# Transposes for row scales and forget logits, and a running sum of log gates formed in token rows

### What is the reference?

```python
def rms_norm(x, g):
    y = x32 * lax.rsqrt(jnp.mean(jnp.square(x32), axis=-1, keepdims=True) + RMS_EPS)
    return (y * g)
...
    u = rms_norm(h, g_mix[i])
    z = u @ w_in[i]
    q_a, k_a, v_a, q_b, k_b, v_b, f_b, gate_logits = jnp.split(z, SPLIT_POINTS, axis=-1)
...
def forgetting_attention(q, k, v, f_logit):
    log_f = jax.nn.log_sigmoid(f_logit.astype(jnp.float32))
    c = jnp.cumsum(log_f, axis=1)
...
        s = jnp.einsum('bhqd,bhsd->bhqs', qb, kh).astype(jnp.float32) * scale
        s = s + cq[..., None] - c_k[:, :, None, :]
```

### What does the change do?

The spreading of R8 and the turning of the forget logits become transposes (pe.transpose) in place of float32 products with the identity and with FOLD, which goes. The high and low parts of the logits, 16 columns for each block of tokens, are then added by a reduction on VectorE. This turning moves from after step 6 of the first loop to after step 5. The running sum is formed in token rows by three products, after step 4 of the second loop (it was after step 5); VectorE copies it back to LF40, twice, and eight transposes after step 6 turn it to head rows. The rest of the diff joins or drops semaphores and is left out here.

```diff
-N_CONST = 4 * P + HEADS
+N_CONST = 4 * P
...
-        IDENT, TRIS, TRIN, ONES = (CONST[:, P * i:P * i + P] for i in range(4))
-        FOLD = CONST[:, 4 * P:N_CONST]
+        IDENT, TRIST, TRINT, ONES = (CONST[:, P * i:P * i + P] for i in range(4))
...
+        c_local, c_placed = signal("c_local"), signal("c_placed")
...
                     for t in range(NT):
-                        ins = pe.matmul(PS[:, t // 4, P * (t % 4):P * (t % 4) + P], R8[:, t:t + 1].to_broadcast([P, P]), IDENT,
-                                        start=True, stop=True)
+                        ins = pe.transpose(PS[:, t // 4, P * (t % 4):P * (t % 4) + P], R8[:, t:t + 1].to_broadcast([P, P]), IDENT)
                     ins.then_inc(*r_spread.up())
-                if k == 6:
-
-                    take(0, *log_dve.of("raw"))
+                if k == 5:
+
+                    take(0, *log_dve.of("sum"))
                     on.wait_ge(*f_copied.of())
                     for t in range(NT):
-                        ins = pe.matmul(PS[:, 0, 8 * t:8 * t + 8], FT[0:16, P * t:P * t + P], FOLD[0:16, :], start=True, stop=True)
+                        ins = pe.transpose(PS[:, 0, 16 * t:16 * t + 16], FT[0:16, P * t:P * t + P], IDENT[0:16, 0:16])
                     ins.then_inc(*f_turned.up())
+                if k == 6:
+
                     take(1, *va_copied.of())
                     on.wait_ge(*band_scaled.of("va"))
                     for s in range(3):
@@ -590,17 +592,21 @@
                         ins.then_inc(*k_sum.up(g))
                 if k % 2:
                     ins.then_inc(*w_used.up(CHUNKS["kb"][k // 2]))
-                if k == 5:
+                if k == 4:
 
                     on.wait_ge(*log_dve.of("done"))
                     on.wait_ge(*later.of(0))
                     take(0, *c_masked.of())
                     take(1, *c_masked.of())
+                    tail = 8 * (NT - 1)
+                    pe.matmul(PS[:, 0, 0:tail], TRIST, LF40[:, 0:NT - 1, 0:8], start=True, stop=False)
+                    pe.matmul(PS[:, 0, 0:tail - 8], ONES, SFX[:, 0:NT - 2, 0:8], start=False, stop=True)
+                    pe.matmul(PS[:, 0, tail:tail + 8], TRINT, LF40[:, NT - 1, 0:8], start=True, stop=True).then_inc(*c_local.up())
+                if k == 6:
+
+                    on.wait_ge(*c_placed.of())
                     for t in range(NT):
-                        o = PS[0:40, t // 4, P * (t % 4):P * (t % 4) + P]
-                        ins = pe.matmul(o, LF40[:, t, :], TRIN if t == NT - 1 else TRIS, start=True, stop=(t >= NT - 2))
-                        if t < NT - 2:
-                            ins = pe.matmul(o, SFX[:, t, :], ONES, start=False, stop=True)
+                        ins = pe.transpose(PS[0:40, t // 4, P * (t % 4):P * (t % 4) + P], LF40[:, t, :], IDENT)
                     ins.then_inc(*c_sum.up())
...
-            dve.tensor_tensor(by_head(f), by_head(PS[:, 0, 0:64]), per_feature(R8, HEADS), ALU.mult).then_inc(*log_dve.up("raw"))
+            high_low = PS[:, 0, 0:128].rearrange("p (t a h) -> p t h a", a=2, h=HEADS)
+            dve.tensor_reduce(by_head(f), high_low, AX.X, ALU.add).then_inc(*log_dve.up("sum"))
+            on.wait_ge(*log_dve.of("sum"))
+            dve.tensor_tensor(by_head(f), by_head(f), per_feature(R8, HEADS), ALU.mult).then_inc(*log_dve.up("raw"))
...
             key_scale(4)
+            on.wait_ge(*c_local.of())
+            dve.tensor_copy(LF40[:, :, 0:8], by_head(PS[:, 0, 0:64]))
+            dve.tensor_copy(LF40[:, :, 32:40], by_head(PS[:, 0, 0:64])).then_inc(*c_placed.up())
             key_scale(5)
             split_to(CHUNKS["kb"][0] + RING - 1)
...
-    const[np.arange(2 * HEADS), 4 * P + np.arange(2 * HEADS) % HEADS] = 1.0
...
```

More of the change, by code:

```diff
@@ L263, in build @@
         f_copied, f_turned = signal("f_copied"), signal("f_turned")
-        log_dve = signal("log_dve", [(n,) for n in ("raw", "f", "min", "neg", "abs", "plus", "back", "err", "inv", "corr", "log", "done")])
+        log_dve = signal("log_dve", [(n,) for n in ("sum", "raw", "f", "min", "neg", "abs", "plus", "back", "err", "inv", "corr", "log", "done")])
         log_act = signal("log_act", [("exp",), ("ln",)])
         later = signal("later", [(t,) for t in range(5, -1, -1)])
+        c_local, c_placed = signal("c_local"), signal("c_placed")
         c_sum, c_masked, bias_high, bias_low = (signal(n) for n in ("c_sum", "c_masked", "bias_high", "bias_low"))
@@ L271, in build @@
         tiles = [(n,) for n in TILE_ORDER]
-        scored, topped, negated, expd, inverted, normed, turned, pt_copied, turned2, pt_copied2 = (
+        scored, topped, negated, expd, inverted, normed, turned, pt_copied = (
             {kind: signal(f"{kind}_{n}", tiles) for kind in ("swa", "fox")}
-            for n in ("scored", "topped", "negated", "expd", "inverted", "normed", "turned", "pt_copied", "turned2", "pt_copied2"))
+            for n in ("scored", "topped", "negated", "expd", "inverted", "normed", "turned", "pt_copied"))
+        turned2, pt_copied2 = ({"fox": signal(f"fox_{n}", tiles)} for n in ("turned2", "pt_copied2"))
         VALUED = (HEADS, 1, 3, 5, 7)
@@ L303, in build @@
         norm_sum = signal("norm_sum", [(n,) for n in NORMS if n != "pool"])
-        norm_meaned, norm_root, norm_first, norm_square, norm_error, norm_rooted = (signal(n, [(v,) for v in NORMS]) for n in (
-            "norm_meaned", "norm_root", "norm_first", "norm_square", "norm_error", "norm_rooted"))
+        norm_meaned, norm_root = (signal(n, [(v,) for v in NORMS]) for n in ("norm_meaned", "norm_root"))
+        norm_newton = signal("norm_newton", [(v, step) for v in NORMS for step in ("first", "square", "error", "rooted")])
         h_added = signal("h_added", [(n, half) for n in ("mix", "down") for half in range(2)] + [("ple", q) for q in range(4)])
@@ L1081, in newton @@
                 on.wait_ge(*norm_root.of(name))
[L1082 to L1089, removed]
+                dve.reciprocal(y, t).then_inc(*norm_newton.up(name, "first"))
+                on.wait_ge(*norm_newton.of(name, "first"))
+                dve.scalar_tensor_tensor(out=t, in0=y, scalar=-0.5, in1=y, op0=ALU.mult, op1=ALU.mult).then_inc(*norm_newton.up(name, "square"))
+                on.wait_ge(*norm_newton.of(name, "square"))
+                dve.tensor_tensor(t, t, m, ALU.mult).then_inc(*norm_newton.up(name, "error"))
+                on.wait_ge(*norm_newton.of(name, "error"))
+                dve.scalar_tensor_tensor(out=y, in0=t, scalar=1.5, in1=y, op0=ALU.add, op1=ALU.mult).then_inc(*norm_newton.up(name, "rooted"))
+                on.wait_ge(*norm_newton.of(name, "rooted"))
             def reduce(name, half):
```

### Where does the old version spend its time?

The page is one execution under the profiler, slowest core; times in us unless marked ns, Lnnn a source line. Parts: engine busy times, 40 slices in busy tenths (PEclk is TensorE's granted clock), DMA queues, the critical chain, the costliest instruction groups (busy, mean ns, idle before and its releaser), DMA issues.

```text
span 466.0 us, 7497 instructions; the slowest of 8 cores (460.0 to 466.0 us)
## 1 busy us (share of the span) xinstructions
PE 446.0 (96%) x3176; PEld 401.3 (86%) x3176; DVE 275.9 (59%) x394; ACT 240.8 (52%) x354; POOL 54.3 (12%) x51
## 2 busy tenths in 40 slices
PE   7999699999999999999999999999999999999895
PEld 3777588987777869889999889999999899989884
DVE  2740077865211287966231889988857762668781
ACT  4744511545343497875340876766655742561361
POOL 0024320000020222434100000000000000005300
PEclk9999899999999999999999999999999999999987
DMA  7979504760000643544858969899898888877861
GB/s 216 328 236 316 177 0 138 213 194 0 1 0 1 202 155 104 173 136 142 250 165 290 293 196 266 274 267 273 264 282 264 258 254 267 251 252 227 270 192 45
DMA packets 25536, 91.26 MB, mean 196 GB/s; under 512 B 3016, under 2 KB 3032, under 8 KB 25376
## 3 DMA queue, kind: packets, MB, share of 16 engines
q1 hardware_dynamic: 23472, 83.40, 58.1%
q0 software_dynamic: 1888, 7.35, 5.5%
q10 hardware_dynamic: 144, 0.04, 0.1%
HBM read 90.26 MB, written 0.52 MB: 195 GB/s over the span
## 4 chain that ended last, share of the span: by engine, by line
PE 60%; DVE 12%; DMA 11%; ACT 8%; issue 6%; POOL 1%; SPq 0%; POOLq 0%; DVEq 0%
PE PS L469 19%; PE PS L480 8%; PE PS L470 7%; PE PS L446 5%; PE PS L447 4%; DMA XRAW<-in_xt 4%; PE PS L448 4%; DMA XTOK<-in_xtok 4%; DVE LOW L1043 3%; DMA RAW<-in_w 3%; ACT HIGH L778 2%; PE PS L473 2%; PE PS L723 2%; DVE WIN L1350 1%; DVE SQR L1095 1%
## 5 line engine op out<-in xcount | busy, mean ns | idle before, releaser
L1043 DVE TENSOR_TENSOR LOW<-RAW,HIGH 128x1024 fp32r<-128x1024 f32 (+1 forms) x108 | 128.4, 1212 | 33.8 <-ACT HIGH L778 33.6
L778 ACT ACTIVATE HIGH<-RAW 128x1024 fp32r<-128x1024 f32 (+1 forms) x108 | 110.5, 1038 | 59.4 <-DMA RAW<-in_w 58.7
L469 PE MATMUL PS<-ACT_A,HIGH 128*128 128x288 f32 x392 | 98.7, 340 | 2.0 <-DVE ACT_A L1305 1.1
L470 PE MATMUL PS<-ACT_A,LOW 128*128 128x144 f32 x392 | 89.9, 229 | 0.0
L469 PEld LDWEIGHTS PS<-ACT_A,HIGH 128*128 128x128 f32 x392 | 73.6, 188 | 3.8 <-issue 3.2
L470 PEld LDWEIGHTS PS<-ACT_A,LOW 128*128 128x128 f32 x392 | 74.8, 191 | 0.1
L469 PE MATMUL PS<-HID,HIGH 128*128 128x288 f32 x248 | 60.8, 339 | 0.9 <-DVE LOW L1043 0.9
L470 PE MATMUL PS<-HID,LOW 128*128 128x144 f32 x248 | 56.9, 229 | 0.0
L469 PEld LDWEIGHTS PS<-HID,HIGH 128*128 128x128 f32 x248 | 46.6, 188 | 1.2 <-DVE LOW L1043 1.2
L470 PEld LDWEIGHTS PS<-HID,LOW 128*128 128x128 f32 x248 | 47.3, 191 | 0.0
L1201 DVE TENSOR_REDUCE SM<-PS 128x1 f32<-128x384 f32 (+1 forms) x18 | 16.0, 888 | 35.6 <-PE PS L627 28.1
(11 more groups left out here) (251 smaller groups left out, 736.1 us busy)
## 6 DMA issues: line engine op xcount, KB each, us to landing
RAW<-in_w SPq DMA_DIRECT2D x148, 512.0 KB, 5.3
XTOK<-in_xtok POOLq DMA_DIRECT2D x8, 512.0 KB, 7.4
XRAW<-in_xt SPq DMA_DIRECT2D x7, 512.0 KB, 12.5
CONSTR_RAW<-in_constr POOLq DMA_DIRECT2D x1, 1164.0 KB, 11.5
RAW<-in_misc SPq DMA_DIRECT2D x4, 264.0 KB, 10.4
H<-in_xt POOLq DMA_DIRECT2D x1, 576.0 KB, 8.4
XRAW<-in_xt SPq DMA_DIRECT2D x2, 256.0 KB, 5.8
GAIN_OUT<-in_gain_out POOLq DMA_DIRECT2D x1, 512.0 KB, 8.1
```

The source lines that it names most:

```text
L469: pe.matmul(both, high, mv, start=first, stop=False)
L470: ins = pe.matmul(low_o, low, mv[:, 0:T], start=False, stop=False)
L778: return act.activation(dst, src, ACT.Copy, **more)
L1043: return dve.tensor_tensor(dst, src, hi.bitcast(F32), ALU.subtract)
```

### What were the times without the change?

| | us |
|---|---|
| time, median of 3 runs | 472.35 (472.08 to 473.48) |
| time of the profiled execution | 468.59 |
| its span, slowest core (core 1) | 466.0 |
| spans of the 8 cores | 460.0 to 466.0 |
| TensorE matmul busy | 446.0 (96%) |
| VectorE busy | 275.9 (59%) |
| ScalarE busy | 240.8 (52%) |
| GpSimd busy | 54.3 (12%) |

### What was expected?

TensorE was taken to bound the kernel where the change acts. Some 2.6 us less TensorE work, with 0.5 off for the late sum, gave a net gain of 2.1: 472.35 - 2.1 = 470.2 us, range 468.6 to 472.3.

### Did it help?

Faster: a run takes 0.61% less time than it did.

| | before | after |
|---|---|---|
| time, median of 6 runs each, us | 472.87 (472.08 to 473.76) | 469.92 (469.32 to 470.99) |
| ratio, with its 95% interval | | 0.9939 (0.9917 to 0.9961) |
| profiled execution, time / span of slowest core, us | 468.59 / 466.0 | 470.02 / 467.6 |
| TensorE instructions | 3176 | 3146 |

The kernel became faster by 0.6%, 2.95 us. The two profiled executions show the opposite order, 466.0 and 467.6 us, and the reason has to be read before anything else: the clock granted to TensorE. The execution profiled before (468.59 us) is also not one of its six timed runs, none of which was under 472.08, and for those six no clock is on record. One piece of each profile shows the difference, before (core 1) and after (core 4); the columns are the stretch, its length, busy us of PE, PEld, DVE, ACT and POOL with their counts, PEclk, DMA share and GB/s.

A forecast was written before the change was run, and what follows sets the result against it.

The forecast's parts named there:

- TensorE bounds the stretch: Between 66 and 79 us TensorE is busy all 13.00 us at full clock, so work leaving it shortens the run.
- The row scales should save 0.8 us: Spreading R8 at L571: eight float32 products taking 1.9 us become eight transposes of about 1.1 us, saving 0.8.
- The logits should save 0.9 us: Turning the forget logits: transposes should take about 1.0 us in place of 1.9, saving 0.9.
- The running sum should save 1.4 us: The sum at L601, 3.2 us, becomes three products (about 0.7) and eight transposes (1.1), saving 1.4.
- Changes between kinds of matmul should give back 0.5 us: On TensorE, two more changes between kinds of matmul give back about 0.5 us of the savings.
- VectorE would hold the sum and cost 0.5 us: Before dense(qb), VectorE's three splits delay reading the sum to about 79.7 us; TensorE is ready at about 79.3; 0.5 taken off.
- TensorE would not wait for the log gates: The log gates, ending at 73.8 us, come about 2 us earlier with their turning, so TensorE should not wait.
- The path feared most: TensorE-VectorE round trip and late sum read stall second loop and dense(qb) start 4 to 5 us, giving about 474.5; slower: 0.06.

### Why was the prediction right?

The prediction was 470.2 us and the time is 469.92, 2.95 us below the 472.87 of before (ratio 0.9939, 0.9917 to 0.9961). The main cause is TensorE time taken out of a stretch in which this engine is never idle. From the first instruction on the row scales to the first product of the queries the kernel took 23.9 to 24.0 us before and takes 20.7 to 20.8 after, on every core. Most of it is the form of 24 instructions: a float32 product leaves two records of TensorE, a float32 transpose one. With the 24 transposes written as products at the same places, the stretch took 23.4 us where the clock stayed full; that is 2.6 us of the 3.2. Most of the gain reaches the end of the program: on cores whose clock was hardly lowered the median span was 462.2 us with the kernel before, 459.8 with the changed one and 462.7 with the products.

- **TensorE bounds the stretch.** Right. Before, it was busy for 13.00 of 13 us there, and no later wait was seen to take the gain back: from the queries to the last norm core 5 took 331.3 us before (mean clock 1.000) and 330.6 after (0.995). With the sum also read ahead of the third split on VectorE, the queries came 3.6 to 3.8 us sooner after the row scales, and that part took 352.7 to 353.0 us where the kernel before took 352.9 to 353.1 at a like clock.
- **The row scales should save 0.8 us.** Right: 1.70 us became 0.79, eight instructions at 0.10 us each in place of 0.21. Both sides were put 0.2 to 0.3 us too high, so their difference held. The price had been read from three transposes in the same loop as at most 0.55 us, which is the length of their overlapping records. The start of the next product, which the trace before has too, gives the 0.10 us that was measured later (65.99 less the 65.69 at which the three start):

```profile
65.99 0.47 PE L446 MATMUL PS<-XH,HIGH 128*128 128x512 f32 x1
```

- **The logits should save 0.9 us.** Too small. The block went from 1.88 to 0.60 us, so 1.3. The forecast gave eight transposes of 16 partitions and 16 columns a price near that of large ones, 0.12 us; they took 0.075. The product form did not care for the columns: its records span 1.95 us with 8 of them (before) and with 16 (products in place of the transposes).
- **The running sum should save 1.4 us.** Too small: 3.18 us became 0.59 for three products and 0.79 for eight transposes, so 1.8. With the old sum put back alone the stretch took 21.9 us, and with the new sum and no wait behind it 20.2, so the new sum is worth 1.7 us.
- **Changes between kinds of matmul should give back 0.5 us.** This step failed. The three blocks save 0.9, 1.3 and 1.8, in all 4.0 us; 24.0 - 20.2 = 3.8 us are seen without the wait. So the further changes cost 0.2 us, not 0.5. It was a guess laid on top of rows that already held such costs.
- **VectorE would hold the sum and cost 0.5 us.** Right in mechanism: the first product of the queries waits 0.56 us for CSUM, the sum as VectorE reads it out of PSUM, and that read starts the moment the third split of the weights ends. With the read put ahead of the third split the wait was gone and the stretch took 20.2 us. That the size held to 0.1 us is in part luck. The forecast had TensorE ready at 79.3 us and the read done by 79.7, 21.5 and 21.9 us after the row scales; both came about 1.3 us sooner, at 20.2 and 20.6, and the two misses cancel.
- **TensorE would not wait for the log gates.** Right: they end at 70.8 us, and TensorE comes at 72.05. They came 3.0 us earlier than before (73.8), not 2. The earlier turning was not run by itself.

Three terms were too cautious by 0.1, 0.4 and 0.4 us and the switches by 0.3, so the stretch gained 3.2 us where 2.1 were forecast. So it is in part luck that the total came within 0.3 us of the forecast: 470.2 was counted from the median of three runs, 472.35, and the median of six is 472.87. The measured gain of 2.95 us is 0.85 above the 2.1 forecast. The interval of the ratio allows 1.8 to 3.9 us, so it can't tell 2.1 from 3.2; the stretch can.

The path feared most, a stall of 4 to 5 us through the round trip between TensorE and VectorE, did not come. The copies of the sum on VectorE are done by 73.2 us and the transposes that need them start at 75.46: two steps of the key loop lie between, which hide the trip.

The Trainium skill, page "Perfetto Trace Analysis", section "Transposes" under "Optimizing Tensor Performance", asks for the transpose instruction in place of a standard matmul wherever a transpose is meant. The trace agrees: 0.10 us against 0.21 us for 128 columns of float32.

### What carries over to other kernels?

A float32 product with an identity left two records on TensorE here and cost 0.21 us for 128 columns, the transpose 0.10. So where only a move is meant, write the transpose; small leftovers (here the adding of high and low parts) can go to an engine with slack. Form a small sum in the layout in which it is narrow (56 columns in one product) and transpose it afterwards, with other TensorE work put between to hide the round trip. Then look at who reads the result: here a 3.49 us run of splits in front of the reader cost 0.56 us, and putting one split behind it removed that. To judge a change of half a per cent, measure a short stretch that repeats to 0.1 us on every core, since the granted clock alone moved whole runs by several per cent.

### What did the runs show of the hardware?

With products in place of the transposes, the clock granted to TensorE fell to half (1.2 GHz) for about 3.3 us on most cores, 7 to 9 us after the row scales began, though the engine was busy all the time. This was seen on 12 of 16 cores in two executions on two chips. On ten of them it made the stretch 25.0 us in place of 23.4; the two others had a clock of 0.81 in the rest of the stretch too and took 28.5. In the same stretch it was not seen on 16 cores with the kernel before, 16 with the changed kernel, 8 with the old sum and 8 with CSUM read early.

The cause of these falls is not shown. The kernel before has as many float32 products in the blocks of the row scales and of the logits, so their number alone is not the reason. At least two things differ. In the kernel before these two blocks start 6.0 us apart and in the variant 4.6 (at full clock), with three and two steps of the key loop between; and its products of the logits have 8 columns where the variant's have 16. Neither was varied alone.

Falls of that length stand ahead of the stretch as well, on some cores of both kernels, but there behind idle time. In the kernel before, TensorE of core 1 waited 3.8 us, up to 50.66, and the clock was at half from there to 54.0; on core 5, where it waited 0.7 us, the clock stayed full.

The Trainium skill, page "TensorE: Matmul & The Clock Gate", section "Part 4: PE-mode transpose", says that in one kernel transposes did not count for the clock as busy time does. No run here shows that: 16 transposes in the places of those products left the clock at 1.00 on every core, but their two blocks take only 0.79 and 0.60 us among other products.

A second thing was how the long falls of the clock spread over the chip. In each of the 75 executions with clocks on record, the two cores of a pair (0 and 1, 2 and 3, 4 and 5, 6 and 7) have mean clocks within 0.02 of each other, while the two pairs of one die (cores 0 to 3, or 4 to 7) can differ by up to 0.15. With the old sum put back, the part from the queries to the last norm took 353.0 us on core 0 (mean clock 0.904) and 331.4 us on core 2 (0.999); core 1 followed core 0, and core 3 core 2.
